# Products into unread PSUM banks at the places where TensorE waits

**Profiler page.** One profiled execution on the slowest core, in us unless ns is written; L12 is line 12 of the kernel. 1 busy time (PEld: TensorE's weight loads), 2 busy tenths in 40 slices (PEclk: granted clock), 3 DMA queues, 4 the chain that ended last, 5 costly groups with the idle time before them and its releaser, 6 DMA issues.

```text
span 795.8 us, 11120 instructions
## 1 busy us (share of the span) xinstructions
PE 683.6 (86%) x4401; PEld 609.3 (77%) x4401; DVE 523.6 (66%) x767; ACT 343.8 (43%) x462; POOL 201.4 (25%) x83
## 2 busy tenths in 40 slices
PE   3799999999889898999999899998269999999600
PEld 1499999999778788888889898886258888877500
DVE  2456999999466554643445547446589899878436
ACT  4542222524033333254266121124358888777312
POOL 4004222223100000000000000000029999896250
PEclk9789999999799999999999999999679999999955
DMA  9934144465306335533333532434948999899387
GB/s 311 349 116 150 64 159 159 165 233 187 110 7 121 19 108 115 106 112 107 107 114 106 166 106 82 156 133 173 378 125 342 395 406 408 351 396 372 140 185 210
DMA packets 80451, 150.22 MB, mean 189 GB/s; under 512 B 11668, under 2 KB 63216, under 8 KB 73712
## 3 DMA queue, kind: packets, MB, share of 16 engines
q1 hardware_dynamic: 62192, 121.25, 45.2%
q10 hardware_dynamic: 14320, 17.77, 6.4%
q0 software_dynamic: 3888, 10.49, 4.9%
HBM read 138.31 MB, written 20.09 MB: 199 GB/s over the span
## 4 chain that ended last, share of the span: by engine, by line
PE 50%; DVE 23%; DMA 13%; issue 5%; ACT 4%; ACTq 2%; POOL 2%; POOLq 0%; SPq 0%; DVEq 0%
PE psum L906 14%; DVE psum L1775 14%; PE psum L1192 7%; PE psum L1150 4%; PE psum L473 4%; PE psum L467 4%; PE psum L468 4%; DMA ya<-y_d,row_i 3%; PE psum L859 3%; DMA down_raw<-in_w_e_down 2%; PE psum L922 2%; DMA w_more<-in_w_ada 2%; PE psum L1002 2%; DMA w_raw<-in_w_in 1%; DMA xg<-h_d,slot_b 1%
## 5 line engine op out<-in xcount | busy, mean ns | idle before, releaser
L906 PE MATMUL psum<-hh,w_h 128*128 128x320 f32 x608 | 145.0, 320 | 2.9 <-ACT modrow L1471 1.9
L906 PE MATMUL psum<-hh,w_l 128*128 128x320 f32 x608 | 139.0, 310 | 0.0
L906 PE MATMUL psum<-hl,w_h 128*128 128x320 f32 x608 | 139.0, 310 | 0.0
L655 POOL DMA_INDIRECT xg<-h_d,slot_i x14 | 33.2, 2372 | 384.2 <-DVE slot_i L573 376.1
L1775 DVE SCALAR_TENSOR_TENSOR psum<-conv,taps,psum 128x760 f32<-128x760 f32 x106 | 107.6, 1015 | 3.6
L906 PEld LDWEIGHTS psum<-hh,w_h 128*128 128x128 f32 x608 | 100.0, 189 | 9.1 <-issue 5.6
L906 PEld LDWEIGHTS psum<-hl,w_h 128*128 128x128 f32 x608 | 102.3, 189 | 0.0
L906 PEld LDWEIGHTS psum<-hh,w_l 128*128 128x128 f32 x608 | 102.1, 189 | 0.0
L678 POOL TENSOR_TENSOR down_l<-down_raw,down_h 128x2048 fp32r<-128x2048 f32 x16 | 88.2, 5515 | 19.0 <-ACT down_h L1581 18.7
L2038 DVE TENSOR_TENSOR w_l<-w_raw,w_h 128x2048 fp32r<-128x2048 f32 x26 | 75.3, 2898 | 11.2 <-ACT w_h L1587 11.2
L851 POOL TENSOR_TENSOR w_l<-w_raw,w_h 128x2048 fp32r<-128x2048 f32 x9 | 41.8, 4639 | 150.5 <-ACT w_h L1302 150.5
(11 more groups left out here) (344 smaller groups left out, 1344.9 us busy)
## 6 DMA issues: line engine op xcount, KB each, us to landing
w_raw<-in_w_ada SPq DMA_DIRECT2D x20, 1024.0 KB, 7.9
w_raw<-in_w_in SPq DMA_DIRECT2D x20, 1024.0 KB, 11.9
down_raw<-in_w_e_down SPq DMA_DIRECT2D x17, 1024.0 KB, 12.4
w_raw<-in_w_e_gate SPq DMA_DIRECT2D x13, 1024.0 KB
w_raw<-in_w_e_up SPq DMA_DIRECT2D x13, 1024.0 KB, 9.5
y_d<-yy ACTq DMA_DIRECT2D x17, 512.0 KB, 8.2
y_d<-in_x_sample SPq DMA_DIRECT2D x10, 512.0 KB, 7.5
w_more<-in_w_ada SPq DMA_DIRECT2D x4, 1024.0 KB, 12.3
```

What stands on the lines that cost most here:

```text
L655: pool.indirect_dma_start(out=xg[:, s, :], out_offset=None, in_=h2_d, in_offset=bass.IndirectOffsetOnAxis(ap=index, axis=0), bounds_check= ...
L906: mm = pe.matmul(psum[:, p + q, 0:HALF], w, r[:, k, q * HALF:(q + 1) * HALF], start=(k == 0 and x == 0), stop=(k == KT - 1 and x == 2))
```

**Timings so far.**

| what | before |
|---|---|
| time, median of 3 runs | 799.31 us (799.11 to 803.48) |
| the profiled execution: its time, its span | 797.68 us, 795.8 us |
| TensorE (PE) busy | 683.6 us, 86% of the span |
| VectorE (DVE) busy | 523.6 us, 66% |
| ScalarE (ACT) busy | 343.8 us, 43% |
| GpSimd (POOL) busy | 201.4 us, 25% |
| share of the chain that ended last | PE 50%, DVE 23%, DMA 13% |
| mean granted clock of TensorE | 0.942 of full |

**Computes.**

```
mod  = silu(cond) @ w_ada + b_ada                    # six parts: shift, scale, gate, twice
h    = rms_norm(x) * (1 + scale1) + shift1
z    = h @ w_in + b_in                               # a, ga, q, k, v, o, gates, g_ma, g_mb
A    = proj(swish(layer_norm(conv31(a * sigmoid(ga)))))
B    = proj(sigmoid(o) * head_norm(bi_mlstm(q, k, v, gates)))
x    = x + gate1 * ((sigmoid(g_ma) * A + sigmoid(g_mb) * B) @ w_o)
h2   = rms_norm(x) * (1 + scale2) + shift2           # the second norm
x    = x + gate2 * moe(h2)                           # top group of 4, top 2 of its 4 experts
y    = rms_norm(x)
```

**Change tried.** A function keep_clock multiplies the constant identb by the constant onesb (bfloat16, 512 columns) a given number of times into a bank of PSUM whose content is not read before it is written anew. It is called in TensorE's stream at seven places: ahead of the chunks 3 to 7 of w_ada, ahead of and behind the transposes of the gates, ahead of the last two transposes of the second norm, and ahead of the first gathered rows.

```diff
--- before.py
+++ after.py
@@ -121,6 +121,7 @@
 INPUT_AT = {0: (0,), 1: (1, 2), 2: (3, 4)}
 SPLIT_H = {3: 0, 4: 1, 6: 2, 7: 3}
 FIRST = (NRAW_ADA, NRAW_ADA + 1)
+WHILE_LOADING = {3: 2, 4: 2, 5: 2, 6: 2, 7: 7}
 TILES, TILES_OF = psum_tiles()
 TILE_AT = {m: n for n, m in enumerate(TILES)}
 UNIT_AT = {m: n for n, m in enumerate(UNITS)}
@@ -864,6 +865,12 @@
         turn(psum[:, 7, 128:144], vrow[0:16, :], 16).then_inc(pe_start, 1)
         pe.wait_ge(cs_done, 1)
 
+        def keep_clock(bank, n):
+
+            for _ in range(n):
+                pe.matmul(psum[:, bank, :], identb[:, :], onesb[:, :].unsqueeze(1).to_broadcast([P, 4, P]),
+                          start=True, stop=True)
+
         def turn_vectors():
 
             pe.wait_ge(vec_in, VEC_IN)
@@ -960,6 +967,7 @@
 
             pe.wait_ge(gate_rows, 1)
             pe.wait_ge(turn_free, 2 * H)
+            keep_clock(open_tile(TILE_AT["gma", 0]), 8)
             pe.wait_ge(conv_step, sum(PSUM_TAPS))
             for t in range(NT):
                 turn(flat[:, 4 * 512 + t * P:4 * 512 + (t + 1) * P], gz[:, 4, t * P:(t + 1) * P])
@@ -1076,6 +1084,10 @@
                     p = g % 2
                     if g >= 2:
                         pe.wait_ge(mods_in, g - 1)
+                if 3 <= g < NRAW_ADA:
+                    if g == 3:
+                        pe.wait_ge(consts, 12)
+                    keep_clock(4 if g < NRAW_ADA - 1 else 3, WHILE_LOADING[g])
                 raw_landed(pe, g)
                 raw = w_more if RING <= g < NRAW_ADA else w_raw
                 for k in range(KT):
@@ -1109,6 +1121,7 @@
                 hook = chain_hook(n) if kind == "gma" else None
                 if kind == "gma" and n == 0:
                     gates_turn()
+                    keep_clock(bank_of(TILE_AT["gma", 0]), 3)
                     pe.wait_ge(gate_tables, 1)
                 w = lambda t: (lambda k: t[:, k * 256 + j * P:k * 256 + (j + 1) * P])
                 gemm(TILE_AT[kind, n], w(hi), w(lo), hook)
@@ -1196,9 +1209,11 @@
                     turn_h2(t - 2)
                 if half and t >= 3:
                     logits(t - 3)
+        keep_clock(7, 8)
         turn_h2(3)
         logits(2)
         logits(3)
+        keep_clock(7, 3)
         turn_h2(4)
         logits(4)
         pe.wait_ge(lgt_done, NT)
@@ -1274,6 +1289,7 @@
             if not first:
                 down(1 - s, b - 1, isinstance(b, int) and b == 1)
 
+        keep_clock(4, 13)
         turn_x(0, 0, 0)
         pe.wait_ge(hots, 2)
         for n in range(2 * NT):
```

**Effect.** Run time stayed within half a per cent, down by 0.47%.

With the products the kernel took 795.71 us in the median of 21 runs (793.56 to 799.26), the kernel before 800.37 us beside it (796.18 to 805.7): a ratio of 0.9953, 95% interval 0.9935 to 0.9971. That is 3.8 us less, interval 2.3 to 5.2 (what the ratio lacks to 1, times 800.37), under half of the forecast.

What follows compares the result with a forecast made beforehand. TensorE was taken to bound most of the kernel, its clock halving behind four waits; gains of 2 us (prologue), 4.2 (tables), 1.3 (second norm) and 1.2 (first rows) sum to 8.7 us, giving 791 us, range 788 to 797.

Steps and rivals of the forecast that it cites:

- 13 products need 3 to 5.5 us of the 6.01 us wait ... so 1.2 us: First gathered rows: 13 filler products fit the 6.01 us wait; DVE's low halves hold most of what follows, gain 1.2 us.
- Second norm ... 1.3 us: Second norm: eight transposes took 1.84 us behind a 2.43 us wait; with the logits behind them, gain 1.3 us.
- Tables of the chains ... a gain of 4.2 us: Chains' tables: clock low for 10.2 us, about 0.8 of it waiting; 9.4/1.8 leaves 5.2, gain 4.2 us.
- 2 us net: Prologue: table blocks and first tiles gain about 3.5 us; seven products before an already landed chunk cost 1.6 us.
- The stages behind are bound by TensorE, so the sum ... should reach the end: Stages behind the four places: TensorE bounds them, so the whole sum of 8.7 us should reach the end.
- The strongest way to the other side: Prologue fillers fail to hold the clock, all run at half speed, tables still drop: 3 to 4 us added, 803 us.

**Why the prediction was wrong.**

Forecast were 791 us, from gains of 2 us in the prologue, 4.2 at the chains' tables, 1.3 at the second norm and 1.2 at the first gathered rows, 8.7 us in all. The time fell to 795.71 us (0.9953, interval 0.9935 to 0.9971), 3.8 us less. The main cause of the gain is the one that was named: TensorE's granted clock falls less behind the waits of the prologue and at the chains' tables. In the prologue it was at its lower level for 10.2 to 13.6 us in four traces without the products there and for none in six with them; at the tables for 6.8 to 10.2 us in three without and for 0 to 3.4 us in seven with. With the products of these two places alone the kernel took 790.80 us against 796.68 and 790.90 against 798.21, 6.5 and 7.9 us less; with those of the tables alone 4.2 us less. The forecast for the two was 6.2. What is missing against the forecast is the gain at the rows, which came to nothing, half of the gain at the norm, and, in the profiled execution, the lead that was lost on the way to the end.

- *"13 products need 3 to 5.5 us of the 6.01 us wait ... so 1.2 us"*, at the first gathered rows: this step failed. The products raised the clock, but in the profiled execution 2.25 us without work were left until the rows landed and 1.19 us before VectorE's low half; the clock was back at 0.50 from 586 us on, so the transposes there took 1.87 us (1.94 before), and the stretch from the router's picks to the first expert took 26.35 us instead of 25.92. In the four traces with the 13 products this stretch took 25.9 us in the mean (24.89 to 26.35), in five without them 25.9 as well (25.35 to 26.42). With 20 products there and 5 more in the second wait the clock stayed up and it took 24.95 us, in one execution; but in one of the four, with 1.52 and 1.16 us of idling left, it stayed up as well. That the idling let the clock fall is therefore likely and not shown.
- *"Second norm ... 1.3 us"*: the mechanism was right, the term was too large. The five traces that hold these products gain 0.6 to 0.7 us between the norm and the picks. The last three products stand where TensorE did not wait, and take back half of the 1.2 us that was gained ahead of them. With the products at the norm and the rows alone the kernel took 796.08 us, 0.7 us less (interval 3.1 less to 1.6 more).
- *"Tables of the chains ... a gain of 4.2 us"*: right in size, 4.2 us with these products alone (2.4 to 6.1), and in part by luck. The 10.2 us at the lower clock were read from one trace, two others of kernels without these products have 6.8, and in four of the seven traces with them the clock still fell for 3.4 us.
- *"2 us net"* in the prologue: not settled. The lead behind it was 0.1 to 3.2 us in six traces, 1.6 in the mean, and 0.4 to 1.0 in three traces without its products, so about 1 us by the traces; the times put it at 3.7 us, good to some 3. In a second trace of the same kernel the clock first rose later, the work behind came 2.6 us later ahead of any filler, and less of the wait on DMA was left to fill.
- *"The stages behind are bound by TensorE, so the sum ... should reach the end"*: this step failed in the profiled execution. Its lead of 7.9 us at 278 us was gone at 353 us: one store of a final state held VectorE and then TensorE for 1.85 us, the heads' norm for 2.74 us, and each time the clock fell behind the wait. The Trainium skill, page "TensorE: Matmul & The Clock Gate", section "HAM oscillation — how this bites in real kernels", describes waits on transfers behind which the next products start at half rate; this trace agrees, with a granted clock of 0.50 and 0.74 us for a pair that takes 0.46 at full clock, though its waits are shorter than the 3 to 5 us of that page's example. In the seven other timed traces no such loss is seen: what they gain or lose there is at most 1.5 us. Three of these, all with the products at the tables, gave back 1.7 to 2.7 us at another place, from 676 us to the end.

What remains open: the change measured 3.8 us less at first and 6.8 us less in a second measurement (interval 4.2 to 9.5). The intervals meet between 4.2 and 5.2 us. How often an execution loses its lead in the chains as the profiled one did was not measured, so that loss is shown for one execution and not as the cause of the median; with the waits on transfers removed from both kernels they lay 4.9 us apart, too uncertain to tell. The strongest way to the other side, fillers that do not hold the clock in the prologue, did not come true: no trace with them has a low clock between 26 and 50 us.

**What to carry to other kernels.**

Filler products pay where real TensorE work stands right behind a wait and everything behind that is bound by TensorE: at the chains' tables 11 products of 2.7 us gave 4.2 us. Fill the last wait before the work too if you can: with 0.5 to 2.3 us left idle in each of the two waits at the gathered rows the clock fell again in three of four traces, with both filled it stayed up in the one execution that was tried. A filler where nobody waits is plain delay. Before such a gain is summed up, look at the low stretch in more than one execution, and at the waits on transfers that lie in the path behind it.

**What the runs showed of the hardware.**

- The same instructions at the same place had about 10.2 us at the lower clock in one execution and 6.8 us in another. A gain read from one trace of such a stretch is therefore uncertain by a third.
- A 0.5 KB store to DRAM on ScalarE's queue took 1.66 us to issue instead of 0.45 and kept VectorE, which writes its buffer next, waiting until 10 us after its issue began; in the trace of before no such store was ever waited for.
- A lead is partly given back in the last slots, where rows are gathered by a table: from 676 us to the end most traces with a lead of over 2 us lost some of it, up to 2.7 us, also the one without any product (1.1 us). Why was not tried.
